# Last tile's down projection by halves of its tokens, with its weights streamed twice

## What was changed

The down steps of the last tile become 44: 22 for token blocks 0 and 1 (together with the decode rows), then 22 for blocks 2 and 3, for which SyncE loads the same 22 blocks of weights again. VectorE evicts and norms blocks 0, 1 and the decode rows in its program ahead of the evictions of blocks 2 and 3, and each store is issued for a finished block, the decode store between the second and the third. All other tiles keep `down`. In the last `join`, `h_cast` of a block stands ahead of the `h_copy` of the block before the last one.

```diff
+        def down_last(j):
+
+            T = TEND - 1
+            hs, dh, fp = j // 22, j // 11 % 2, j % 11
+            pe.wait_ge(*d_dn[j % 4][T, j])
+            if j == 0:
+                pe.wait_ge(*f_v[T, NF - 1, "HD"])
+                pe.wait_ge(*f_v[SMP, NF - 1, "HD"])
+            if hs == 0:
+                for f2 in range(2):
+                    f = 2 * fp + f2
+                    m = pe.matmul(ps[4 + dh][0:NS, :], hid_e[:, f, :], wdn[:, j % 4, f2, :], start=f == 0, stop=f == NF - 1)
+                if fp == 10:
+                    m.then_inc(*f_p.tick(SMP, dh, "ACC"))
+            for s in (2 * hs, 2 * hs + 1):
+                if hs == 1 and fp == 0:
+                    pe.wait_ge(*f_v[T, dh, s - 2, "DN"])
+                for f2 in range(2):
+                    f = 2 * fp + f2
+                    m = pe.matmul(ps[2 * dh + s % 2][:, :], hidT[:, f, s * 128:(s + 1) * 128], wdn[:, j % 4, f2, :],
+                                  start=f == 0, stop=f == NF - 1)
+                if fp == 10 and s % 2 == 0:
+                    m.then_inc(*f_p.tick(T, dh, s, "ACC"))
+            m.then_inc(*f_p.tick(T, j, "D"))
...
-                down(T, i)
+                if n < TEND:
+                    down(T, i)
+            if n == TEND:
+                for j in range(2 * NF):
+                    down_last(j)
...
             if n + 1 == TEND:
                 for s in range(nsub):
                     ln_sqrt(n, s, 1)
-                for s in range(4):
+                h_cast(n, 0)
+                h_cast(n, 1)
+                for s in range(2, 4):
+                    h_copy(n, s - 2)
                     h_cast(n, s)
-                h_copy(n, s)
+                h_copy(n, 2)
+                h_copy(n, 3)
                 return
...
-        for s in range(4):
+        for s in range(2):
             ln_sqrt(TEND - 1, s, 2)
         ln_sqrt(SMP, 0, 2)
+        for s in range(2, 4):
+            ln_sqrt(TEND - 1, s, 2)
...
+        def last_evac(dh, s):
+            T = TEND - 1
+            ve.wait_ge(*(f_p[T, 22 * (s // 2) + 11 * dh + 10, "D"] if s % 2 else f_p[T, dh, s, "ACC"]))
+            if dh == 0:
+                ve.wait_ge(*o_a[T, s, "HB"])
+            h = xh[:, T % 2, s, dh * 512:(dh + 1) * 512]
+            stt(h, h, ALPHA, ps[2 * dh + s % 2][:, :], ALU.mult, ALU.add).then_inc(*f_v.tick(T, dh, s, "DN"))
...
-            else:
-                smp_evac(0)
-                down_evac(T, 0)
-                smp_evac(1)
-            down_evac(T, 1)
-            if n < TEND:
+                down_evac(T, 1)
                 join(n)
         T = TEND - 1
-        for s in range(4):
+        for dh in range(2):
+            for s in range(2):
+                last_evac(dh, s)
+            smp_evac(dh)
+        for s in range(2):
             ln_stats(T, s, 2)
             ln_mul(T, s, 2, OFF_L2G)
-            if s:
-                ln_add(T, s - 1, 2, OFF_L2B)
-        ln_add(T, 3, 2, OFF_L2B)
         ve.wait_ge(*o_v[T, 0, 2, "AG"])
         ln_stats(SMP, 0, 2)
+        for s in range(2):
+            ln_add(T, s, 2, OFF_L2B)
+            last_evac(0, 2 + s)
         ln_mul(SMP, 0, 2, OFF_L2G)
         ln_add(SMP, 0, 2, OFF_L2B)
+        for s in range(2, 4):
+            last_evac(1, s)
+            ln_stats(T, s, 2)
+            ln_mul(T, s, 2, OFF_L2G)
+        for s in range(2, 4):
+            ln_add(T, s, 2, OFF_L2B)
...
-            sp.dma_start(out=wdn[:, i % 4, :, :].rearrange("p a n -> p (a n)"), in_=wdn_b[i]).then_inc(*d_dn[i % 4].tick(T, i))
+            sp.dma_start(out=wdn[:, i % 4, :, :].rearrange("p a n -> p (a n)"), in_=wdn_b[i % NF]).then_inc(*d_dn[i % 4].tick(T, i))
...
-            for i in range(4, NF):
+            for i in range(4, 2 * NF if is_last(T) else NF):
                 dn_load(T, i)
...
-        for s in range(4):
+        for s in range(2):
             y_store(TEND - 1, s)
         sp.wait_ge(*o_v[SMP, 0, 2, "ADD"])
         sp.dma_start(out=ys, in_=h_of(SMP, 0, 2)).then_inc(*d_out.tick("ys"))
+        for s in range(2, 4):
+            y_store(TEND - 1, s)
```

## What the kernel has to compute

```python
h1 = layer_norm(ALPHA * x + y_mix, ln1_g, ln1_b)
hid = jax.nn.silu(jnp.einsum('bsd,df->bsf', h1, w_gate)) * jnp.einsum('bsd,df->bsf', h1, w_up)
ffn = jnp.einsum('bsf,fd->bsd', hid, w_down)
h2 = layer_norm(ALPHA * h1 + ffn, ln2_g, ln2_b)
```

## The kernel as it stood

| | us |
|---|---|
| median of 3 runs | 1776.69 |
| the profiled execution, its own time | 1765.45 |
| its span on core 2, the slowest | 1763.9 |
| spans of cores 0 to 7 | 1762.2, 1744.7, 1763.9, 1751.3, 1762.7, 1749.2, 1744.5, 1752.4 |
| busy: TensorE | 1569.4 (89%) |
| busy: VectorE | 1164.0 (66%) |
| busy: ScalarE | 864.9 (49%) |
| core 2: last tile's first gate matmul | starts at 1593.96 |
| core 2: last tile's first down matmul | starts at 1684.17 |
| core 2: last tile's last down matmul | ends at 1736.63 |

### Profiler output for the unedited kernel

How to read it: one execution, slowest core, us unless ns; L and a number is a source line. 1 busy time by engine, 2 the same in 40 slices (tenths; PEclk the granted TensorE clock), 3 DMA queues, 4 the chain that set the end, 5 groups by cost and what they waited for, 6 DMA issues and landing times.

```text
span 1763.9 us, 27291 instructions; the slowest of 8 cores (1744.5 to 1763.9 us)
## 1 busy us (share of the span) xinstructions
PE 1569.4 (89%) x8282; PEld 722.9 (41%) x8282; DVE 1164.0 (66%) x2196; ACT 864.9 (49%) x1471; POOL 120.0 (7%) x82
## 2 busy tenths in 40 slices
PE   4577776589999999999999999999999999968994
PEld 1233332234444444544454445444543444334531
DVE  2676798665647875786587658856785678563315
ACT  2787887836623662465247415731672276223100
POOL 3200002000110020002000200020002000100000
PEclk9788897789999999999999999999999999988997
DMA  9999991462542364147504740564156326512622
GB/s 153 162 140 124 120 124 58 46 150 89 183 140 61 112 223 140 45 136 244 126 23 141 249 121 25 172 215 108 49 178 203 90 72 211 163 52 96 185 84 78
DMA packets 92981, 224.49 MB, mean 127 GB/s; under 512 B 16708, under 2 KB 36292, under 8 KB 92104
## 3 DMA queue, kind: packets, MB, share of 16 engines
q1 hardware_dynamic: 63272, 180.82, 32.2%
q0 software_dynamic: 29568, 41.93, 18.6%
HBM read 246.88 MB, written 37.10 MB: 161 GB/s over the span
## 4 chain that ended last, share of the span: by engine, by line
PE 76%; issue 8%; DVE 8%; ACT 4%; DMA 3%; another core or an unknown queue 1%; DVEq 0%; ACTq 0%; POOL 0%; POOLq 0%; SPq 0%
PE ps L719 17%; PE ps L696 16%; PE ps L681 16%; PE ps L385 7%; PE ps L737 5%; PE ps L394 3%; PE ps L428 2%; PE ps L620 2%; DVE xh L1143 1%; DVE bnst L1454 1%; PE ps L432 1%; DMA w_in_sb<-w_in 1%; PE ps L631 1%; DMA hidT<-xmainT 1%; PE ps L754 1%
## 5 line engine op out<-in xcount | busy, mean ns | idle before, releaser
L681 PE MATMUL ps<-h1T,wgu 128*128 128x512 bf16 x1408 | 338.9, 380 | 2.9 <-ACT h1T L1025 1.5
L696 PE MATMUL ps<-h1T,wgu 128*128 128x512 bf16 x1408 | 338.0, 380 | 0.4 <-DVE hidT L1485 0.2
L719 PE MATMUL ps<-wdn,hidT 128*128 128x512 bf16 x1408 | 324.7, 379 | 10.7 <-DVE xh L1143 7.7
L1485 DVE TENSOR_TENSOR hidT<-hs_sb,ps 128x512 bf16<-128x512 f32 x176 | 120.6, 685 | 167.9 <-PE ps L696 94.0
L696 PEld LDWEIGHTS ps<-h1T,wgu 128*128 128x128 bf16 x1408 | 137.6, 98 | 165.7 <-issue 4.1
L681 PEld LDWEIGHTS ps<-h1T,wgu 128*128 128x128 bf16 x1408 | 137.3, 98 | 166.1 <-issue 8.7
L719 PEld LDWEIGHTS ps<-wdn,hidT 128*128 128x128 bf16 x1408 | 129.7, 98 | 172.2 <-issue 36.0
L1143 DVE SCALAR_TENSOR_TENSOR xh<-xh,st,vrow_sb 128x1024 f32<-128x1024 f32 (+1 forms) x132 | 168.8, 1283 | 7.2 <-DVE st L1460 0.3
L1032 ACT ACTIVATE hs_sb<-ps 128x512 f32<-128x512 f32 x176 | 102.2, 593 | 110.9 <-PE ps L683 62.5
L983 ACT ACTIVATE pg_sb<-ps 128x512 bf16<-128x512 f32 x128 | 69.5, 595 | 171.4 <-PE ps L620 171.3
L1654 POOL TENSOR_TENSOR xh<-xh,vrow_sb 128x1024 f32<-128x1024 f32 (+1 forms) x33 | 83.4, 2538 | 909.5 <-DMA xh<-xmain 909.3
(11 more groups left out here) (234 smaller groups left out, 2110.4 us busy)
## 6 DMA issues: line engine op xcount, KB each, us to landing
wgu<-wgu_b SPq DMA_DIRECT2D x176, 512.0 KB, 4.1
wdn<-wdn_b SPq DMA_DIRECT2D x176, 256.0 KB, 2.7
xh<-xmain SPq DMA_DIRECT2D x32, 512.0 KB, 6.7
yp<-xh SPq DMA_DIRECT2D x32, 512.0 KB, 6.9
wgu_b<-w_gu POOLq DMA_DIRECT2D x6, 1536.0 KB, 48.7
xh<-xpreT POOLq DMA_DIRECT2D x8, 1024.0 KB, 33.0
hidT<-xmainT POOLq DMA_DIRECT2D x8, 1024.0 KB, 9.5
vrow_sb<-vrow SPq DMA_DIRECT2D x1, 3204.0 KB, 26.1
```

What stands on the lines that cost most here:

```text
L681: m = pe.matmul(bG[:, :], wgu[:, sl, 0, k, :], h1T[:, k, :], start=k == 0, stop=k == 7)
L696: m = pe.matmul(bU[:, :], wgu[:, sl, 1, k, :], h1T[:, k, :], start=k == 0, stop=k == 7)
L719: m = pe.matmul(ps[s][:, :], hidT[:, f, s * 128:(s + 1) * 128], wdn[:, i % 4, f2, :], start=f == 0, stop=f == NF - 1)
L1485: ve.tensor_tensor(hidT[:, f, :], sg[:, f % 2, :], ps[(2 * f + 1) % 4][:, :], ALU.mult).then_inc(*f_v.tick(T, f, "HD"))
```

## Measured

The edit saved 0.74% of the run time.

| | before | after |
|---|---|---|
| median, us | 1775.91 (4 runs, 1771.15 to 2026.03) | 1760.38 (4 runs, 1758.82 to 1761.19) |
| ratio | 1 | 0.9926, 95% interval 0.991 to 0.9943 |
| the profiled execution's own time, us | 1765.45 | 1758.82 |
| its span on the slowest core, us | 1763.9 (core 2) | 1757.3 (core 6) |

The kernel is 0.74% faster: 13.1 us of 1775.91, with an interval of 10.1 to 16.0 us.

A forecast was written before the change was run, and what follows sets the result against it. TensorE was taken to bound the bulk, VectorE the stretch behind the last matmul. End -13, price +4 and join -4 give -13 us; from runs between 1771 and 1777, 1762 us was predicted, 8 times in 10 between 1751 and 1772.

The forecast's parts named there:

- The end: Behind the last tile's last matmul: norms of two blocks and the decode rows move under matmuls, some 14 us stay, 13 removed.
- TensorE's own work unchanged by the split: Last tile's down projection: TensorE's matmuls stay the same in number; no time of their own was added.
- The price: Second half of the last down projection: repeated weight loads just miss being hidden, 1.1 us a step for 0.92, 4 us added.
- Stores stand behind all loads and hardly compete: Last tile's second half: stores queue behind all weight loads on SyncE, so they hardly compete; no size given.
- The join: Last tile's join: casts one ahead remove most of ScalarE's 5.4 us idle behind transposes, 4 us removed.
- The sum: Whole kernel: end, price and join together, -13 + 4 - 4 = -13 us.
- The way to a slower kernel: Second half: about 150 GB/s per core, 1.7 us a step, 17 us more, about 1779 us; slower by over 2%: 0.02.

## Looking back

### Why the prediction was right, and which term was mis-sized

The main cause of the gain is the overlap: the second norms of half the last tile's tokens and of the decode rows moved under the matmuls of the second half (the 22 steps for token blocks 2 and 3), and the stretch from the last matmul to the end fell from 27.4 to 13.4 us on every core. With these norms and their stores put back behind the last matmul, and the rest of the change kept, the stretch was 27.4 us again and the kernel took 1.0022 of the time before (0.9997 to 1.0047).

- *The end: 13 us removed.* Right in mechanism and nearly in size; it was 14.0. The forecast left two blocks of 4.46 us, two small pieces, and 3 us for the last copy and store behind the last matmul, 13.3 us, and added a wait or two for some 14 us; 13.4 us were measured. It also held that 19 us of VectorE work fit under 20 us of matmuls. They took 18.3 us, but that half lasted 27.5 us, so this alone is no test; with eight weight buffers, where the half lasted 19.2 us, the work took 16.8 us and VectorE still idled for 2.2 us.
- *TensorE's own work unchanged by the split.* Right. With the repeated loads left out, the second half took 19.2 us and the down projection 52.3 to 52.7 us, as before the change.
- *The price: 1.1 us in place of 0.92 on each of 22 steps, 4 us added.* This is the mis-sized term: it was 6.9 us.

  The mechanism was named rightly, a load that takes longer to land than the three steps that hide it. But the forecast's own numbers do not give it: three steps of 0.92 us are 2.76 us and would just have hidden the 2.6 us of a load, and the 1.1 us was put on them, not worked out from them. Both numbers were off. An undisturbed step is 19.2 / 22 = 0.87 us, not 0.92: eight matmuls, one every 0.216 us, are 1.73 us, and the 1.85 us that were halved hold 0.12 us beyond them at the end of the last matmul. And the landing time of 2.6 us was taken from a stretch in which about 110 GB/s flowed, one 256 KB load in a step of 2.38 us (the forecast's 129 GB/s is such a load in one slice of 2.03 us); under the doubled stream its median was 3.0 to 3.7 us by core, with single loads up to 5.1.

  On the slowest core a buffer's round is at least 3.7 us to land and 0.86 us to be used, which four buffers turn into (3.7 + 0.86) / 4 = 1.14 us a step; measured there was 27.5 / 22 = 1.25, and over all cores 25.9 / 22 = 1.18. So the loaded step is 0.08 us above the forecast and the bare one 0.05 us below it, and 22 times the two make the 2.9 us that were missed. Eight buffers instead of four, with the same bytes, took the second half from 25.9 to 19.4 us; by the same sum they would allow (4.2 + 0.86) / 8 = 0.63 us a step, an estimate from the median landing on one core, so that TensorE's own 0.87 us set the pace.

  The Trainium skill, "SBUF — State Buffer", section "The DMA setup-cost knee", gives a transfer a fixed part of about 2 us and adds the bytes over 436 GB/s; for 256 KB that makes 2.6 us, an estimate by that page, which agrees with the 2.6 us of the trace before and not with the 3.7 us under the doubled stream, where the measurement decides.
- *Stores stand behind all loads and hardly compete.* Nearly right: on core 6 the first store was issued at 1738.6 us, behind the last load at 1738.1, while the last loads were still on their way. The last two took 3.8 us to land as a mean over all cores, against 3.2 us where the norms and stores came behind the last matmul, and there the second half was 25.4 us against 25.9; so by these two executions the stores cost some 0.5 us, which is less than the scatter between cores.
- *The join, by casts put one block ahead of the copies: 4 us removed.* Right in mechanism, a little small: 4.8. ScalarE's idle fell from 5.4 to 0.8 us. With the old order of the join put back alone, it was 5.4 again, and the kernel took 0.9973 of the time before.
- *The sum.* -13 us was forecast, the stages give -12.1 and the runs -13.1 (10.1 to 16.0). The price was 2.9 us too low and the two gains together 1.8 us too low, and these nearly cancel. That the total is closer than its largest miss is luck.
- *The way to a slower kernel: cores that stream at once get only about 150 GB/s each, a step takes 1.7 us and the second half 17 us more.* It did not come: the second half ran at 236 GB/s on the slowest core with four buffers, and at 328 with eight.

What stays open is where the landing time grows from 2.6 to 3.7 us, in the core's own DMA engines or in the memory that the cores share. No run separates the two.

### What to carry to other kernels

When norms and stores stand bare behind the last matmul, split the last stage by rows, not by columns, so that the first rows are complete early. The weights have to be read twice, and that is cheap while the loads keep up. Size the buffers for the shorter step with the landing time under the new load, not the one that the old trace shows: a step takes at least (landing + use) / buffers, and with uneven landings somewhat more (1.25 us measured where this gave 1.14). Buffers that an earlier stage has left are free. When one engine's instructions alternate with another's answers, put the next block's first instruction ahead of the last block's second.

### What the runs showed of the hardware that was not expected

- A 256 KB load took 2.6 us from issue to landing where one was due every 2.38 us (110 GB/s), 3.7 us at the median with four buffers on the core that moved 236 GB/s, and up to 6.7 us with eight buffers, and yet one core's rate rose to 328 GB/s there, stores included, in a program in which all eight cores stream such loads. How far their streams overlap in time was not measured. The Trainium skill, "HBM Reference", section "Specifications (TRN2)", gives each of two cores that share a memory stack about 358 GB/s when both stream; the 328 GB/s, a mean over 19.2 us, lie under that, single slices of half a microsecond reach 402 GB/s before any store, and no run here shows whether the share is a limit.
- TensorE's granted clock stayed at 1.00, the 2.4 GHz level, through the second half on core 6, although TensorE was busy for only 20.77 of 27.50 us there.
- Halving the steps cost TensorE nothing: 22 steps of ten matmuls took 52.3 us, and 22 of six with 22 of four took 52.3 to 52.7 us when no load was waited for.
